# A third staging buffer for expert outputs in a routed MoE layer

**Profiler page.** How to read it: one execution, slowest core, us unless ns; L and a number is a source line. 1 busy time by engine, 2 the same in 40 slices (tenths; PEclk the granted TensorE clock), 3 DMA queues, 4 the chain that set the end, 5 groups by cost and what they waited for, 6 DMA issues and landing times.

```text
span 913.4 us, 18255 instructions
## 1 busy us (share of the span) xinstructions
PE 830.8 (91%) x7674; PEld 484.4 (53%) x7674; DVE 434.9 (48%) x833; ACT 199.5 (22%) x530; POOL 224.2 (25%) x256
## 2 busy tenths in 40 slices
PE   1899999999899999989999991999998999998994
PEld 1666666677544555544444441555554555555551
DVE  1553246965674677783231448542222223323238
ACT  5421002232324544430001202111111111111113
POOL 0249999950142433320000000010000000000040
PEclk9999999999999999999999995899999999999997
DMA  9944754697320000395000005599999999999373
GB/s 359 420 201 160 272 213 186 209 284 275 138 57 1 0 1 1 120 383 216 1 24 23 24 23 173 189 393 420 396 407 396 372 400 390 404 410 419 154 238 133
DMA packets 42521, 202.84 MB, mean 222 GB/s; under 512 B 7439, under 2 KB 16455, under 8 KB 25287
## 3 DMA queue, kind: packets, MB, share of 16 engines
q1 hardware_dynamic: 22032, 162.84, 44.7%
q0 software_dynamic: 6368, 23.07, 7.4%
q10 hardware_dynamic: 14039, 15.76, 5.4%
HBM read 176.85 MB, written 22.18 MB: 218 GB/s over the span
## 4 chain that ended last, share of the span: by engine, by line
PE 78%; DVE 9%; DMA 8%; issue 2%; ACT 1%; ACTq 1%; POOL 0%; SPq 0%; POOLq 0%; DVEq 0%
PE bank L1064 18%; PE bank L931 15%; PE bank L705 14%; PE bank L1077 8%; PE bank L797 8%; DMA yT<-w_late 2%; DMA slot_out<-yT 2%; PE bank L622 2%; PE bank L1054 2%; PE bank L896 1%; DVE ex L1934 1%; PE bank L1069 1%; PE bank L906 1%; PE bank L836 1%; DMA ring<-w_ring 1%
## 5 line engine op out<-in xcount | busy, mean ns | idle before, releaser
L2234 DVE TENSOR_TENSOR bcT<-bcT,bank 128x128 f32<-128x128 f32 x51 | 14.6, 287 | 164.8 <-ACT bcT L1487 164.8
L1064 PE MATMUL bank<-ring,yT 128*32 128x256 f32 x1280 | 78.8, 387 | 0.7 <-PE bank L1077 0.7
L1064 PE MATMUL bank<-ex,yT 128*32 128x256 f32 x1184 | 73.6, 391 | 3.4 <-ACT yT L1480 2.2
L797 PE MATMUL bank<-ring,hT 128*128 128x512 f32 x160 | 73.4, 593 | 0.1
L1697 POOL DMA_INDIRECT yT<-h_dram,token_of x16 | 16.1, 1008 | 232.4 <-PE bank L1054 215.8
L931 PE MATMUL bank<-ring,yT 128*128 128x512 f32 x160 | 70.9, 593 | 0.8 <-DVE yT L1995 0.8
L705 PE MATMUL bank<-hT,ring 128*128 128x320 f32 x240 | 69.6, 433 | 2.0 <-DMA ring<-w_ring 1.7
L1689 POOL TENSOR_TENSOR ex<-ex,dts 128x512 f32<-128x512 f32 x40 | 45.2, 1132 | 83.2 <-ACT ex L1395 83.2
L705 PEld LDWEIGHTS bank<-hT,ring 128*128 128x128 f32 x240 | 45.1, 190 | 20.7 <-DVE hT L1771 1.9
L1395 ACT ACTIVATE ex<-bank,dts 128x128 f32<-128x128 f32 x160 | 45.4, 369 | 49.1 <-PE bank L883 49.1
L1064 PEld LDWEIGHTS bank<-ring,yT 128*32 128x32 f32 x1280 | 39.7, 111 | 27.6 <-issue 2.9
(11 more groups left out here) (344 smaller groups left out, 1403.9 us busy)
## 6 DMA issues: line engine op xcount, KB each, us to landing
ex<-w_exp SPq DMA_DIRECT2D x36, 1024.0 KB, 21.5
ring<-w_exp SPq DMA_DIRECT2D x36, 1024.0 KB, 19.7
ring<-w_ring SPq DMA_DIRECT2D x13, 2048.0 KB, 12.6
yT<-w_late SPq DMA_DIRECT2D x16, 1024.0 KB, 6.6
hT<-w_exp SPq DMA_DIRECT2D x12, 1024.0 KB, 20.8
uT<-w_exp SPq DMA_DIRECT2D x12, 1024.0 KB, 22.2
slot_out<-ex POOLq DMA_DIRECT2D x14, 512.0 KB, 20.3
ex<-x SPq DMA_DIRECT2D x5, 512.0 KB, 7.4
```

What stands on the lines that cost most here:

```text
L797: mm = pe.matmul(z_bank(jg)[:, :], hT[:, k, j * P:(j + 1) * P], w[:, k, :], start=(k == 0), stop=(k == KT - 1), skip_group_check=True)
L1064: mm = pe.matmul(psb[v % 2][g * TU:(g + 1) * TU, 0:256], xgT[b][:, k, u * TU:(u + 1) * TU], w[:, kk, g, :], start=(k == 0), stop=(k == KT ...
L2234: tt(ab[v % 2], sg[v % 2], psb[v % 2][:, P:2 * P], ALU.mult).then_inc(s_ac, 1)
```

**Timings so far.**

| what | value |
|---|---|
| time, median of 3 runs | 913.16 us (912.62 to 918.64) |
| the profiled execution's own time | 915.43 us |
| its span | 913.4 us |
| PE busy | 830.8 us (91%) |
| DVE busy | 434.9 us (48%) |
| ACT busy | 199.5 us (22%) |
| granted TensorE clock, mean of the span | 0.968 |
| expert weight loads, 1 MB each | ex and ring 72, hT and uT 24 |
| chain that ended last, by line | DMA slot_out<-yT 2%; PE L1064 18%; PE L1077 8% |

**Reference program.**

```python
def routed_moe(h, w_router, router_bias, w_gate, w_up, w_down):
    ...
    g = jnp.einsum("td,edf->tef", t, w_gate)
    u = jnp.einsum("td,edf->tef", t, w_up)
    a = jax.nn.silu(g) * u * combine[..., None].astype(g.dtype)
    out = jnp.einsum("tef,efd->td", a, w_down)
    return out.reshape(b, L, d)

def trunk_layer(...):
    ...
    h2 = rmsnorm(x, norm2_w) * (1.0 + scale2) + shift2
    x = x + gate2 * routed_moe(h2, w_router, router_bias, w_gate, w_up, w_down)
```

**Change tried.** The list of staging buffers becomes three long: the new one is the last 1024 columns of `uT`, where a row of `gate2` lies until the start of the stage. Tile q uses buffer q mod 3, so the first unit of tile q waits until tile q-3 is stored. The loop's tiles now use the buffer in `yT`, the final tile the one in `btok`. The new buffer's stores are counted on an existing semaphore, which already stands at 16 from an earlier load; `stored` adds those 16.

```diff
-        s_yst = [sem(f"expert_outputs_stored_{i}") for i in range(2)]
+        s_yst = [sem(f"expert_outputs_stored_{i}") for i in range(2)] + [s_wo3]
...
-        yo = [t.rearrange("p (u c) -> p u c", u=4) for t in (zf[:, 4 * D:5 * D], btf[:, 0:D])]
+        yo_rows = [zf[:, 4 * D:5 * D], btf[:, 0:D], uf[:, 4 * D:5 * D]]
+        yo = [t.rearrange("p (u c) -> p u c", u=4) for t in yo_rows]
+        LY, FY = NQT % 3, (NQT + 1) % 3
+
+        def stored(b, k):
+
+            return 64 * k + 16 * (b == 2)
...
-        last_out = (zf[:, 4 * D:5 * D], btf[:, 0:D])[FB]
+        last_out = yo_rows[FY]
...
-                    store(slice(t * P, t * P + size * TU), qs % 2, size)
+                    store(slice(t * P, t * P + size * TU), qs % 3, size)
...
-                        "(u t) c -> t u c", t=TU), yo[LB][g * TU:(g + 1) * TU, :, :]).then_inc(s_yst[LB], 16)
+                        "(u t) c -> t u c", t=TU), yo[LY][g * TU:(g + 1) * TU, :, :]).then_inc(s_yst[LY], 16)
...
-            pool.wait_ge(s_yst[LB], k_loop * 64 + 64 * (NQT // 2))
-            pool.wait_ge(s_yst[1 - LB], 64 * (NQT - NQT // 2))
+            pool.wait_ge(s_yst[LY], k_loop * 64 + stored(LY, NQT // 3))
+            for b in (FY, 3 - LY - FY):
+                pool.wait_ge(s_yst[b], stored(b, (NQT + 2 - b) // 3))
...
-                if u == 0 and q >= 2:
-                    dve.wait_ge(s_yst[q % 2], 64 * (q // 2))
-                copy_out(v, q % 2, u)
+                if u == 0 and q >= 3:
+                    dve.wait_ge(s_yst[q % 3], stored(q % 3, q // 3))
+                copy_out(v, q % 3, u)
...
-            dve.wait_ge(s_yst[FB], 64 * (NQT - NQT // 2))
+            dve.wait_ge(s_yst[FY], stored(FY, (NQT + 2 - FY) // 3))
```

More of the change, by code:

```diff
@@ L325, in trunk_kernel @@
         s_adu = sem("late_ada_halves_used")
-        s_wo3 = sem("last_output_weights_loaded")
+        s_wo3 = sem("last_output_weights_loaded_then_expert_outputs_stored_2")
         s_used = sem("ring_chunks_used")
@@ L1525, in _ @@
             t, size = TILES[NQT - 1]
-            store(slice(t * P, t * P + size * TU), (NQT - 1) % 2, size)
+            store(slice(t * P, t * P + size * TU), (NQT - 1) % 3, size)
             act.wait_ge(s_xtp, NQT + 2)
@@ L2319, in _ @@
                         if w == 1:
-                            dve.wait_ge(s_yst[LB], i * 64 + 64 * (NQT // 2))
-                        copy_out(v - 1, LB, w - 1)
+                            dve.wait_ge(s_yst[LY], i * 64 + stored(LY, NQT // 3))
+                        copy_out(v - 1, LY, w - 1)
                 dve.wait_ge(s_xtp, i + (NQT + 3))
@@ L2326, in _ @@
                 dve.wait_ge(s_dn, i * 4 + (NV + 4))
-                copy_out(NV + 3, LB, 3)
+                copy_out(NV + 3, LY, 3)
             def add_rows(j):
```

**Estimate beforehand.** The prediction took TensorE to bound the kernel where the change acts. Stop 3.6, half clock 1.7 and half group behind it 0.8 sum to 6.1 us, giving 907.3 us, range 905.5 to 912.5 us.

**Effect.** The edit hardly moved the run time (-0.38%).

The kernel with three buffers took 910.81 us (median; 907.36 to 916.46), the kernel before beside it 914.89 us. The ratio is 0.9962, 95% interval 0.9947 to 0.9978: about 3.5 us faster (0.38%), where 6.1 us were forecast; the two medians lie 4.1 us apart. Of one run against another little can be read: both kernels scatter by 9 to 10 us. The profiled execution of the kernel after lies well above its median, 916.22 us with a span of 914.1 us, against 913.4 us before.

What follows compares the result with a forecast made beforehand.

Steps and rivals of the forecast that it cites:

- the one before tile 6: Experts' stage: VectorE waits 10.53 us for tile 4's stores, TensorE stands still 3.62 us; a third buffer regains 3.6 us.
- the weights still arrive in time: Later experts: weight chunks still land in time for a TensorE 6 us earlier; tightest margin found some 7 us.
- the half clock behind the stop: Behind the gap before tile 6: 32 matmuls take 1.7 us more, the half group that follows an estimated 0.8 us.
- the tail: After the loop: as long as before, so no gain or loss there.
- The shorter waits are hidden: VectorE's other waits for staging-buffer stores are hidden by TensorE's lead of two units, so removing them gives nothing.
- The prediction's other outcome: Later experts: weights don't hold, TensorE stands for the regained time, falls to half clock again; kernel ends near 916 us.

**Why the prediction was right in direction and too large in size.**

The third buffer made the kernel about 3.5 us faster, because it takes away one stop of TensorE, the one before tile 6. The forecast was 6.1 us. The step that failed is that the weights still arrive in time for a TensorE that runs ahead: it was put at no cost, and TensorE stood 1.0 to 2.3 us for them. Two smaller steps failed too: the half clock behind the stop was counted in full from one trace, and the tail was taken to stay as it was. (The forecast of 907.3 us is the span of 913.4 us less 6.1; from the time of 913.16 us it would have been 907.1.)

The traces, in us, counted from the start of the experts' stage; the clock columns are the length of a stretch times one less its granted clock, so they hold idle time at half clock too:

| kernel | idle before tile 6 | clock, 12 us around it | weight waits | clock, 8 us behind the loop's entry | stage start to end |
|---|---|---|---|---|---|
| before | 3.62 | 3.36 | 0 | 0 | 342.65 |
| before | 2.98 | 0 | 0 | 1.68 | 338.94 |
| before | 2.93 | 1.68 | 0 | 1.68 | 341.19 |
| before, light weights | 3.62 | 3.24 | 0 | 0 | 342.28 |
| three buffers | 0 | 0 | 0.98 | 1.68 | 339.12 |
| three buffers | 0 | 0 | 2.26 | 1.68 | 338.96 |
| third buffer for tile 6 alone | 0 | 0 | 1.69 | 1.68 | 337.92 |
| three buffers, light weights | 0 | 0 | 0 | 0 | 335.19 |
| three buffers, light weights | 0 | 0 | 0 | 0 | 335.66 |
| before, the stop filled with matmuls | 0 | 0 | 0 | 1.60 | 338.94 |
| three buffers, light weights, loop's entry filled | 0 | 0 | 0 | 0 | 335.33 |

(The third row and the first with light weights and three buffers hold a wait of 1.0 and 1.3 us for a gather of tokens early in the stage. "Light weights" loads half of the bytes for the experts 9 to 13.)

- **Where the gain comes from: right, and shown.** The prediction said that of all of VectorE's waits for a staging buffer's stores only the one before tile 6 counts, since a tile of one unit stands ahead of it. With the third buffer given to that tile alone the kernel measured 0.9973 of the time before (0.9954 to 0.9992), the full change 0.9962 (0.9947 to 0.9978), though VectorE still waited 15.1 us for stores elsewhere. The main cause of the measured gain is this one stop of TensorE, 2.9 to 3.6 us of idle time, that the third buffer takes away.
- **The shorter waits are hidden: right.** Of the 10.5 us that VectorE waited before tile 6, TensorE's lead over it hid 6.9 us (10.53 - 3.62); the other waits of up to 5.4 us never reach TensorE.
- **The half clock behind the stop was counted as certain: this term was wrong.** The sum had 3.6 us of stop and 2.5 us of half clock, from one trace. In that trace the half clock cost a little more: from the first matmul behind the stop to the second group after it took 713.04 - 706.63 = 6.41 us against 710.04 - 706.31 = 3.73 us in a trace of the same kernel without it, 2.68 us. But three of four traces with the stop open show it in some degree (3.36, 3.24 and 1.68 us in the clock column), one doesn't at all. Stop and clock together, from the group before the stop to the second group behind it, cost 6.4, 3.1, 4.7 and 6.4 us in the four traces (11.94, 8.62, 10.26 and 11.99 us against 5.57 us without a stop), 5.1 us on the mean and not 6.1. Such a term is a chance times a price and not a price. The Trainium skill, "TensorE: Matmul & The Clock Gate", section "Part 1: The HAM clock gate", says that the number of matmuls at the lower clock at a kernel's start varies between runs of the same kernel. Behind this stop the traces show the like: the first 32 matmuls took 3.64, 3.48 and 1.93 us in three traces of one kernel.
- **The weights arrive in time: wrong, and this gives back 1.2 to 2.7 us.** The prediction found a tightest margin of some 7 us in the trace before, set it against a TensorE 6 us earlier, and took the landing times as fixed or slightly earlier. The chunk that was waited for had a margin of 8.0 us (landed at 779.3, wanted near 787.3). In the kernel after it was wanted 5.9 us earlier, counted from the stage's start, and it landed 3.1 us later on the same count: 8.0 - 5.9 - 3.1 = -1.0 us, the wait in the trace. It was issued 6.0 us earlier, but took 27.9 us for 18.8 us. The transfers were nearly saturated before, at a busy share of 1.02 in almost every stretch; asking earlier only put more of them in flight at once. All seven traces with full weights agree: counted from the stage's start, this chunk was issued between 182.2 and 189.8 us and landed between 208.6 and 211.7 us, and it was the three without a stop, which asked first, that got it last (211.0 to 211.7 against 208.6 to 209.5 us). The idle time was 0.98, 2.26 and 1.69 us in these three; from the second group behind the stop's place to the loop they took 1.2, 2.7 and 2.1 us longer than the 130.55 us of the others. With half of the bytes for the experts 9 to 13 the wait is gone in all three traces with three buffers, and with two buffers the same saving is worth nothing that could be measured (0.9994, 0.9980 to 1.0009). The prediction's other outcome, that TensorE stands for all of the regained time and falls to half clock once more, came in part: it stood, for less, and the clock stayed at 1.00 behind the wait.
- **The tail after the loop's start is as long as before: wrong in the trace.** At the loop's entry TensorE is idle for 0.37 and some 2.2 us, with two buffers and with three. In six of ten traces in which this idle stands, it has half clock behind it; in the trace of the kernel after that costs 1.4 us for the first 32 matmuls (3.33 us against 1.93 us). All three with full weights and no stop have it, and two of three of the kernel before. Seen by the weights it is six of seven traces with full loads and none of three with light ones, so the lighter loads may have taken away this loss as well as the wait; that is not shown. That the change makes it more frequent isn't shown either; in the first pair of traces it accounts for the 1.33 us that the tail became longer.
- **What this sums to.** In the first pair of traces the stop and the clock behind it were worth 6.37 us. Given back were 0.31 us up to the stop, where the start of the stage stood a little longer at half clock, 1.20 us from there to the loop, 1.17 us of it at the weight wait, and 1.33 us of tail: 6.37 - 0.31 - 1.20 - 1.33 = 3.53 us. So the 6.1 us of the forecast were close in this pair, since both are read from the one trace of before, which had the full half clock; that is luck of the trace. All of the shortfall of the pair is what was given back. With the weight bytes halved and the loop's entry filled the three buffers measured 0.9944 (0.9924 to 0.9965), 5.1 us faster than before: near the forecast size, once the two losses are away.
- **What stays open.** Timed alone, the lighter weights with three buffers gave 0.9967 and 0.9947, the full weights 0.9962 and 0.9981. The direction of the means agrees with 1 to 2 us, but the intervals overlap and the pairs were timed on different chips; the weights' share rests on the traces. Filling the stop with matmuls and leaving two buffers measured 1.0006 (0.9986 to 1.0027), which does not settle what the clock behind the stop costs on the mean. Nor was it settled why the same chunk lands 2 to 3 us later, counted from the stage's start, when it is asked for earlier. And whether the half clock at the loop's entry has to do with the weight loads is open.

**What to carry to other kernels.**

A stop that is taken away is worth its idle time; the half clock behind it is worth its price times its frequency, for which one trace is not enough. Where transfers are saturated, as here, a margin read from the trace can shrink from both sides once the engine runs ahead: it wants the data earlier, and an earlier request took longer to land. And with tiles of uneven size, look for the small one: two buffers are too few just behind it, and one more buffer for the tile behind it does as much as one for all.

**What the runs showed of the hardware.**

- An idle time of less than 3 us can cost half clock. The same 2.6 us of idle at the loop's entry had it in six of ten traces (granted clock 0.79 or 0.80 over 8 us) and full clock in four; a stop of 2.98 us before tile 6 had none, one of 2.93 us had 1.68 us of it.
- Stores share the transfer engines with 1 MB weight loads, though another engine issues them: the four transfers of tile 4's row, 128 KB each, took up to 17.2 us, while four of the same size from the same engine, issued from 868.5 us on when the weight loads were over, took 2.1 to 3.4 us. The Trainium skill, "DMA: Bandwidth & Descriptors", section "Issuing engines are not separate DMA queues", says that transfers from all issuing engines run on the same 16 DMA engines and interleave; the trace agrees, with these 17.2 us against 2.1 us.
- Time to land is no property of a transfer: for the same 1 MB chunk it was 18.8 us and 27.9 us at nearly the same bandwidth (407 and 408 GB/s from 760 us to the loop).
